# Packed low-rank products, split evictions and an early first load in a one-core decoder step

**Trace summary.** How to read it: one execution, slowest core, us unless ns; L and a number is a source line. 1 busy time by engine, 2 the same in 40 slices (tenths; PEclk the granted TensorE clock), 3 DMA queues, 4 the chain that set the end, 5 groups by cost and what they waited for, 6 DMA issues and landing times. The chain is left out here.

```text
span 4032.4 us, 71373 instructions
## 1 busy us (share of the span) xinstructions
PE 3333.9 (83%) x27000; PEld 1934.7 (48%) x27001; DVE 1586.6 (39%) x3166; ACT 1017.3 (25%) x1600; POOL 644.6 (16%) x502
## 2 busy tenths in 40 slices
PE   5599996799897593899997499996995875999864
PEld 1266653688887352333332246665984441333321
DVE  0210010576777585222222732002764853222226
ACT  0100021322321220344332100113662212433322
POOL 0000001332323023000000100000861321000001
PEclk8799987899998796999998789998997977999987
DMA  9754422112111636799996632216745446999995
GB/s 397 272 214 171 169 91 90 66 41 70 49 41 42 223 123 253 269 360 398 399 397 262 259 84 73 73 68 119 189 144 171 143 179 237 390 399 398 396 349 205
DMA packets 366497, 833.86 MB, mean 207 GB/s; under 512 B 35614, under 2 KB 123952, under 8 KB 360521
## 3 DMA queue, kind: packets, MB, share of 16 engines
q1 hardware_dynamic: 276876, 485.28, 35.4%
q0 software_dynamic: 61968, 244.44, 15.5%
q10 hardware_dynamic: 27408, 100.66, 6.4%
HBM read 667.97 MB, written 166.56 MB: 207 GB/s over the span
## 5 line engine op out<-in xcount | busy, mean ns | idle before, releaser
L2090 PE MATMUL moe_ps_h<-experts_w_in,moe_xT 128*64 x1472 | 656.2, 603 | 74.1 <-DVE moe_lane L2234 51.6
L2093 PE MATMUL moe_ps_h<-moe_lane,moe_xT 128*64 128x512 f32 x1472 | 656.4, 603 | 0.0
L2090 PEld LDWEIGHTS moe_ps_h<-experts_w_in,moe_xT 128*64 128x64 f32 x1472 | 199.4, 139 | 488.0 <-issue 488.0
L2090 PE MATMUL moe_ps_y<-experts_w_out,moe_hT 128*64 x768 | 344.3, 602 | 18.7 <-ACT moe_lane L2168 18.7
L2093 PE MATMUL moe_ps_y<-moe_lane,moe_hT 128*64 128x512 f32 x768 | 344.3, 602 | 0.0
L2168 ACT ACTIVATE moe_lane<-experts_w_in 128x1024 f32 x190 | 200.0, 1055 | 562.4 <-SPq L2005 222.2
L2688 PE MATMUL qkv_ps<-qkv_hh,projections_wr 128*128 128x352 f32 (+1 forms) x1152 | 336.4, 454 | 2.6 <-DVE projections_x L2621 2.6
L451 PE MATMUL mix_ps<-first_mix,first_wr 128*128 128x344 f32 x1152 | 333.4, 452 | 0.9 <-ACT mix_hT L487 0.9
L2234 DVE COPY moe_lane<-experts_w_in 128x1024 f32 x190 | 130.4, 696 | 441.9 <-SPq L2005 200.6
L2688 PEld LDWEIGHTS qkv_ps<-qkv_hh,projections_wr 128*128 128x128 f32 x1152 | 219.1, 191 | 116.5 <-DVE projections_x L2621 2.8
L451 PEld LDWEIGHTS mix_ps<-first_mix,first_wr 128*128 128x128 f32 x1152 | 218.8, 190 | 115.1 <-ACT mix_hT L487 1.1
(11 more groups left out here) (414 smaller groups left out, 5466.2 us busy)
## 6 DMA issues: line engine op xcount, KB each, us to landing
experts_w_in<-in_moe_w_in_dram SPq DMA_DIRECT2D x116, 2048.0 KB, 22.4
experts_w_out<-in_moe_w_out_dram POOLq DMA_DIRECT2D x58, 2048.0 KB, 13.9
ada_w<-in_ada_w_dram SPq DMA_DIRECT2D x32, 1536.0 KB, 21.6
moe_X<-t_xs_d ACTq DMA_DIRECT2D x52, 512.0 KB
t_proj_d<-mix_ev POOLq DMA_DIRECT2D x48, 516.0 KB
experts_w_in<-in_moe_w_in_dram ACTq DMA_DIRECT2D x6, 4096.0 KB, 13.7
t_ysl_d<-moe_y ACTq DMA_DIRECT2D x48, 512.0 KB, 7.3
wkv_raw<-t_proj_d SPq DMA_DIRECT2D x40, 516.0 KB
```

Of the source, the lines that this page charges most:

```text
L2090: ins = pe.matmul(out[column(0), half], lhsT[:, k, column(0)], rhs, start=start and i == 0, stop=stop and i == 1)
L2093: ins = pe.matmul(out[column(1), half], lhsT[:, k, column(1)], lane[:, q % LANE, i], start=start and i == 0, stop=stop and i == 1)
```

**Old kernel.**

| what | us |
|---|---|
| median of three runs (4024.27 to 4031.95) | 4030.71 |
| profiled execution, its own time | 4034.16 |
| profiled execution, span | 4032.4 |
| TensorE busy in the span | 3333.9 (83%) |
| VectorE, ScalarE, POOL busy | 1586.6, 1017.3, 644.6 |

**Computes.**

```python
xx = h_prev - h
xr, xw, xk, xv, xa, xg = [h + xx * mu[i] for i in range(6)]
r, k, v = xr @ w_rkv[0], xk @ w_rkv[1], xv @ w_rkv[2]      # 1024 -> 1024
w_log = -softplus(-(w0 + tanh(xw @ w1) @ w2)) - 0.5         # 1024 -> 64 -> 1024
a_lr = sigmoid(a0 + (xa @ a1) @ a2)                         # 1024 -> 64 -> 1024
g = sigmoid(xg @ g1) @ g2                                   # 1024 -> 160 -> 1024
```

**Change tried.** The low-rank part of `phase_mix` is written anew. The products of w and a with `w1` stand side by side in the two column halves of the array (output partitions 0 to 63 and 64 to 127), those with `w2` in its two row halves; the output of the latter goes by slices of 344 columns into four pairs of PSUM banks, ScalarE evicting w's and VectorE a's. For g, the 32 last rows of the hidden layer are summed in four column quarters, two pieces in each over the eight, and a product with a matrix `fold` of four stacked identities adds the four parts and writes the sum three times, so that the last 32 rows of `g2` are multiplied for three slices in three row quarters. The order of the mixed input 5's pieces in VectorE's list changes with it. `ada`, `part` and `hid2` move into dead buffers; `ev` has four places. SP loads the weights of w, a and g2 in one go. The buffer `mix[0]` becomes `lead`, which lives on into the recurrence: once it is dead and the first blocks of w and a are stored, SP loads the five tiles of head pair 0 into it (`load_raw`), while `phase_mix` is still at work. In `phase_qkv` ScalarE writes the queries' form and VectorE, after it, the other; the units rotate over three PSUM banks.

```diff
-        self.mix = self.sb("mix", [P, 2, KC, NT])
+        self.mix = (self.lead, self.sb("mix", [P, KC, NT]))
...
+        ada = ev[0:NC].rearrange("p a n -> p (a n)")[:, 0:2 * D]
+        part, hid2 = xx[:, 0, :], xx[:, 1, :]
...
             def _(sp):
-                for n, (g0, a1, a2, wid, _, _) in enumerate(LORA):
-                    if n:
-                        sp.wait_ge(s_g, g0)
-                    sp.dma_start(w1[:, :, 0:wid], ...); sp.dma_start(w2[0:min(wid, P), :], ...)
+                for x, (a1, a2) in enumerate((("rwkv_w1", "rwkv_w2"), ("rwkv_a1", "rwkv_a2"))):
+                    h = slice(64 * x, 64 * x + 64)
+                    sp.dma_start(w1[:, :, h], ...); sp.dma_start(w2[h, :], T[a2])
+                sp.dma_start(g2a[:], T["rwkv_g2"][0:P, :])
+                for x in range(3):
+                    sp.dma_start(g2b[32 * x:32 * x + 32, :], T["rwkv_g2"][P:160, :])
+                sp.wait_ge(s_f, 1)
+                sp.dma_start(w1[:], T["rwkv_g1"]...)
+                sp.wait_ge(s_evf[0], 16 * (NRKV // 2 + 1))
+                sp.wait_ge(s_evf[2], 16)
+                R.load_raw(sp, 0)
...
             def _(dve):
+                link(dve.tensor_reduce(fold[:, 0, :], ident[:]..., AX, ALU.add))
+                dve.tensor_copy(fold[:, 1:4, :], fold[:, 0:1, :].broadcast_to([P, 3, 32]))
...
+                dve.wait_ge(s_f, 1)
+                ready = 0
+                for n in range(NSL):
+                    o, x = divmod(n, 3)
+                    if n in (0, 12, 23):
+                        mixed(5, 5, ready)
+                        ready += 1
+                    if x == 0 and o >= 2:
+                        dve.wait_ge(s_evf[2 + o % 2], 16 * (o // 2))
+                    dve.wait_ge(s_wa, n + 1)
+                    dve.tensor_copy(ev[:, 2 + o % 2, x * SL:(x + 1) * SL], bank[2 * (n % 4) + 1][:, 0:SL]).then_inc(s_ae, 1)
+                for k in range(ready, KC):
+                    mixed(5, 5, k)
+                dve.wait_ge(s_f, 2)
+                dve.tensor_copy(part..., ps[1][:, :, 0:SL]).then_inc(s_gp, 1)
...
             def _(pe):
+                for k in range(KC):
+                    pe.wait_ge(s_mx, KC * 4 + k + 1)
+                    for b3 in range(3):
+                        for a in range(2):
+                            ins = pe.matmul(bank[b3][64 * a:64 * a + 64, 0:SL], w1[:, k, 64 * a:64 * a + 64], sl(mix[1 - a][:, k, :], b3), ...)
+                ins.then_inc(s_f, 1)
+                pe.wait_ge(s_hid, 2)
+                for n in range(NSL):
+                    o, b3 = divmod(n, 3)
+                    if n >= 4:
+                        pe.wait_ge(s_we, n - 3)
+                        pe.wait_ge(s_ae, n - 3)
+                    for a in range(2):
+                        h = slice(64 * a, 64 * a + 64)
+                        ins = pe.matmul(bank[2 * (n % 4) + a][:, 0:SL], w2[h, o * P:(o + 1) * P], sl(hid[h, :], b3), ...)
+                    ins.then_inc(s_wa, 1)
+                ... (g: 24 products of 128 rows, 24 of 32 rows in four column quarters, fold)
+                for o in range(KC):
+                    for b3 in range(3):
+                        pe.matmul(bank[3 * (o % 2) + b3][:, 0:SL], g2a[:, c], sl(hid, b3), start=True, stop=False)
+                    for b3 in range(3):
+                        h = slice(32 * b3, 32 * b3 + 32)
+                        ins = pe.matmul(bank[3 * (o % 2) + b3][:, 0:SL], g2b[h, c], sl(hid2[h, :], b3), start=False, stop=True)
+                    ins.then_inc(s_g2, 1)
...
             def _(act):
+                act.activation(three(hid[0:64, :]), ps[0][0:64, :, 0:SL], ACT.Tanh).then_inc(s_hid, 1)
+                act.activation(three(hid[64:P, :]), ps[0][64:P, :, 0:SL], ACT.Copy).then_inc(s_hid, 1)
+                for n in range(NSL):
+                    o, x = divmod(n, 3)
+                    if x == 0:
+                        act.wait_ge(s_evf[o % 2], 16 * (NRKV // 2 + o // 2))
+                    act.wait_ge(s_wa, n + 1)
+                    act.activation(ev[:, o % 2, x * SL:(x + 1) * SL], bank[2 * (n % 4)][:, 0:SL], ACT.Copy).then_inc(s_we, 1)
...
+    def load_raw(self, eng, c):
+        for i in (3, 1, 4, 0, 2):
+            eng.dma_start(self.lead[:, i, :], self.T["proj_d"][i, c * P:(c + 1) * P, :]).then_inc(self.s_raw, 16)
... (phase_wkv: load(0) at its start is gone; phase_qkv:)
+        turn = lambda u: (ps[0], ps[1], ps[0])[u % 3][:, (0, 0, 1)[u % 3], :]
...
-                    dve.wait_ge(s_xt, u + 1)
-                    for a in range(2):
-                        ins = dve.tensor_scalar(hh[:, a, k, ...], ps[u % 2][:, 0, :], ...)
+                    dve.wait_ge(s_hq, u + 1)
+                    dve.tensor_scalar(hh[:, 1, k, ...], turn(u), ...).then_inc(s_h, 1)
...
+                    act.wait_ge(s_xt, u + 1)
+                    act.activation(hh[:, 0, k, ...], turn(u), ACT.Identity, scale=..., bias=...).then_inc(s_hq, 1)
```

More of the change, by code:

```diff
@@ L313, in phase_mix @@
         with nc.Block() as block:
[L317 to L323, removed]
+            NRKV = 3 * KC
+            NSL = 3 * KC
+            bank = [ps[x // 3][:, x % 3, :] for x in range(6)] + [pm[:, x, :] for x in range(2)]
             @block.sync
@@ new lines, in _ @@
+                ins.then_inc(s_f, 1)
+                pe.wait_ge(s_fd, 1)
+                pe.wait_ge(s_gp, 1)
+                for b3 in range(3):
+                    ins = pe.matmul(bank[3 + b3][:, 0:SL], fold[:].rearrange("p a j -> p (a j)"), sl(part, b3), start=True, stop=True)
+                ins.then_inc(s_gs, 1)
+                pe.wait_ge(s_gh, 1)
+                for o in range(KC):
+                    c = slice(o * P, (o + 1) * P)
+                    if o == 1:
+                        pe.wait_ge(s_gh, 2)
+                    if o >= 2:
+                        pe.wait_ge(s_ge, o - 1)
+                    for b3 in range(3):
+                        pe.matmul(bank[3 * (o % 2) + b3][:, 0:SL], g2a[:, c], sl(hid, b3), start=True, stop=False)
+                    if o == 0:
+                        pe.wait_ge(s_gh, 2)
+                    for b3 in range(3):
+                        h = slice(32 * b3, 32 * b3 + 32)
+                        ins = pe.matmul(bank[3 * (o % 2) + b3][:, 0:SL], g2b[h, c], sl(hid2[h, :], b3), start=False, stop=True)
+                    ins.then_inc(s_g2, 1)
@@ new lines, in _ @@
+                act.wait_ge(s_sh, 1)
+                for n in range(NRKV):
+                    act.wait_ge(s_g, n + 1)
+                    if n >= 2:
+                        act.wait_ge(s_evf[n % 2], 16 * (n // 2))
+                    act.activation(three(ev[:, n % 2]), ps[n % 2][:, :, 0:SL], ACT.Copy).then_inc(s_e, 1)
+                act.wait_ge(s_f, 1)
+                act.activation(three(hid[0:64, :]), ps[0][0:64, :, 0:SL], ACT.Tanh).then_inc(s_hid, 1)
+                act.activation(three(hid[64:P, :]), ps[0][64:P, :, 0:SL], ACT.Copy).then_inc(s_hid, 1)
@@ L506 @@
+                act.activation(three(hid2), ps[1][:, :, 0:SL], ACT.Sigmoid).then_inc(s_gh, 1)
+                for o in range(KC):
+                    act.wait_ge(s_evf[o % 2], 16 * ((NRKV + KC) // 2 + o // 2))
+                    act.wait_ge(s_g2, o + 1)
+                    act.activation(three(ev[:, o % 2]), ps[o % 2][:, :, 0:SL], ACT.Copy).then_inc(s_ge, 1)
 class Steps:
@@ L2713, in _ @@
             def _(act):
+                act.wait_ge(s_m, 2)
+                for u in range(2 * KC):
+                    k, half = divmod(u, 2)
+                    act.wait_ge(s_xt, u + 1)
+                    act.activation(hh[:, 0, k, half * 512:half * 512 + 512], turn(u), ACT.Identity,
+                                   scale=mod[:, 1, k, NS:NC], bias=mod[:, 0, k, NS:NC]).then_inc(s_hq, 1)
                 for t in range(TT):
@@ L3086, in yoco_step @@
     with Recurrence(nc, T) as R:
-        with First(nc, T) as F:
+        with First(nc, T, R.lead) as F:
             phase_ada(nc, T, F)
```

162 lines of the change are left out of this document (85 added, 77 removed).

**Estimate beforehand.** TensorE was taken to set the low-rank part's pace (146.6 us). Savings of 54.7 there, 10.6 from head pair 0's tiles and 7 in the projections sum to 72.3 off 4030.7: 3959 us forecast, range 3944 to 3982.

**Effect.** New time over old: 0.9835, so faster.

| | before | after |
|---|---|---|
| median, us (lowest to highest, runs) | 4027.49 (4023.63 to 4031.95, 4) | 3960.89 (3952.13 to 3970.86, 4) |
| profiled execution (span) | 4034.16 (4032.4) | 3958.92 (3957.3) |

The ratio after to before is 0.9835, with a 95% interval of 0.9808 to 0.9862: 66.6 us less by the medians, 75.2 by the two profiled executions. Forecast were 3959 us, 72.3 less than 4030.71; the median before now holds a fourth execution and is 3.2 lower. One later execution of the changed kernel, in a slow state at a mean granted clock of 0.28, took 11548.19 us and is in no comparison.

The account below looks back on a forecast made before the run.

Parts of the forecast that it names:

- first product of w, a: Low-rank part: start 1.4 us later, waiting for a's mixed pieces, then 24 packs running together, 13.9 us.
- hidden tiles: Between the first and second products of w and a: two ScalarE activations one after the other, 2.8 us.
- second product, last slice: w and a: TensorE's 13.9 us becomes a wait for stores, 27 (ends 22 and 31), plus 0.6 for the last slice.
- g's first product: Low-rank part: 24 products, six column-quarter packs, four shape changes and 2.0 us lost to a low clock; 20.2 us.
- fold: Between g's products: VectorE copies 1032 columns, some waits, then three products; 3.2 us.
- g's second product: End of the low-rank part: eight blocks at 2.85 us with three row quarters run together; 22.8 us.
- head pair 0's tiles: Recurrence's start: tiles already there, so its first instruction moves from 693.31 to about 682.7; 10.6 us less.
- projections, to the first query product: Transposes with evictions split over three banks: 5.6 us less, 9.2 if TensorE gets 2.4 GHz; 7 taken.
- Rivals D and E: Low-rank part: row packs go in turn, 3972, chance 0.05 (D); packs in turn at 1.2 GHz, 4098, chance 0.04 (E).
- Rival A: Second product of w and a runs at 1.2 GHz: 31 us, 4 more, 3963 in all; chance 0.20.
- Rival C: Second product of w and a: stores set the pace, 45.6 us with the loads, 18.6 more, 3978; chance 0.10.
- B: Low clock stays to the end of the phase, through g's products: with A 39.5 more, about 3998; chance 0.06.

Follow-up runs that it names:

- experiment 6: Changed kernel with w's 24 first-product packs issued before a's, so column halves do not stand side by side; 3971.06 us, one execution.
- experiment 5: Changed kernel with each of the 24 packs of w and a's second product issued twice into the same banks; 3964.53 us, one execution.
- experiment 7: Changed kernel with the three products of g's last 32 rows all in the first row quarter, so in turn; 3977.17 us, one execution.
- experiment 1: Changed kernel with head pair 0's five early loads ordered behind VectorE's last eviction of a; median 3958.29 us, ratio 0.9821.
- experiments 3, 4: 3: changed kernel, loads after the stores, eight more store buffers, 3954.04 us; 4: the same, hidden tiles split between ScalarE and VectorE, 3945.73 us.
- experiment 2: Changed kernel with head pair 0's five loads back at the start of the recurrence; median 3964.03 us, ratio 0.9835.
- experiment 8: Two kernels against the changed one: projections' old evictions by VectorE from two banks, 3974.70 us; split evictions over two banks, 3978.25 us, one execution.

**Why the prediction was right.**

It forecast 3959 us, and 3960.89 was measured. By its own steps, in the profiled execution:

| step | forecast | measured |
|---|---|---|
| first product of w, a | 1.4 + 13.9 | 1.5 + 14.0 |
| hidden tiles | 2.8 | 2.3 |
| second product, last slice | 27.6 | 31.75 |
| g's first product | 20.2 | 20.3 |
| fold | 3.2 | 3.3 |
| g's second product | 22.8 | 21.8 |
| low-rank part | 91.9 (-54.7) | 95.0 (-51.6) |
| head pair 0's tiles | -10.6 | -10.4 |
| projections, to the first query product | -7 | -12.2 |
| sum | -72.3 | -74.2 (profiled -75.2) |

*The packs run together.* The unit price of 0.578 us, taken from two column halves at 512 columns and from attention's row halves, held for column halves (experiment 6), row halves (a pack each 0.58 us in experiment 5) and three row quarters (experiment 7). Rivals D and E are refuted. A block of g took 2.72 instead of 2.85: the quarters occupy 0.78 (0.578 and 0.2) and the 128-row products 1.93 (1.73 and 0.2), so a change of shape costs 0.2, as taken, and the 0.1 added for weight loads isn't there. The low clock at the start of g's first product cost 2.2 (9.41 - 7.21), against 2.0 forecast. The rule of the Trainium skill that was weighed ("TensorE: Matmul & The Clock Gate", Part 3, "Measured speedup vs the span model") would price the three quarters, as an estimate from its figure for three tiles, at 0.73 and with a change of shape at 0.93; the row has 0.78. The column quarters, six packs in two times 1.88 us (584.48 to 586.36), come to 3.76 with their changes of shape, where the rule, as an estimate from its figure for four tiles, gives 4.5 without them. The measurement decides: here these packs cost no more than one product.

*The step that was mis-sized: the second product.* 27.6 was taken, 31 was the upper end, 31.75 came. The prediction had the mechanism, a wait for stores in place of TensorE's work, and saw that the loads would come among them. Its own bound from the DMA engines' rate, with stores and loads one behind the other, was 2.5 + 24.6 + 1.7 = 28.8. It went below that, to 27, because the loads might stay behind the stores (21.5). They don't: they are issued among them, lengthen the buffers' turns from 3.0 to 6.1 us (experiment 1) to 7.9 to 11.4, and cost 6.1 to 7.4, near the 7.2 of their bytes. That was the first step that failed; it is 1.2 of the 4.15 between the sum's 27.6 and 31.75. By the same terms the change measured 2.8 to the first store (546.18), 26.1 to the end of the last wait for one (572.32) and 2.8 behind it. The rate was as assumed, 364 GB/s at a share of 0.95 for 365; the 26.1 are 1.5 over the 24.6, about 1.1 of it the time from the first issue (546.18) until the engines move data (547.25). The 1.7 behind became 2.8, because "three mixed pieces of 1.22 hide behind VectorE's waits" holds for two: the third, 1.28 us, stands in front of the last eviction (573.17). For the stores alone, 20.1 us for twelve against 17.4, the four buffers also left the engines short of work at times (a share of 0.87). With more buffers the product passes in 16.3 to 18.0 (experiments 3, 4), not because the stores are faster but because they end beside g's first product. No run moves the third mixed piece out of the way, so that its 1.3 us would be gained is not shown.

*Rival A* gave 31 for this product and 3963 for the whole, nearer than the forecast's own 27, but for another reason. The clock is 0.86 in the stretch, low behind the 6.05 us wait (0.50 from 560 to 565 us) and at the end, where TensorE stands again, and 13.9 us more of TensorE's work make the stage just 5.3 longer (experiment 5). Behind the 6.05 us wait TensorE was at 1.2 GHz (3.77 for 12 records), but that set the end of nothing there. That the array is cold after a wait for DMA is also what the Trainium skill says ("TensorE: Matmul & The Clock Gate", "HAM oscillation"), and the row agrees. *Rival C* named the right resource with too large a price: 45.6 against 31.75, because it took 242 to 248 GB/s where 364 were moved. *B*: from 584.48 on the products have their full speed.

*The tiles of head pair 0.* The forecast counted 10.6 gained, and the start moved so. That the loads cost 6 in the stage before was partly in its 27, not in this term; taken together they bring 2.3 at the recurrence's start (experiment 2).

*The projections* gave 12.2, not 7, and more than the upper end of 9.2. That end came with the condition "should TensorE be granted 2.4 GHz in it", and it was: the stretch gave 9.1. The "first key products gain too" had no number in the sum; they and what follows gave 3.1 in this profile, and nothing in three of the nine profiles with the same projections (experiment 8). This error of 5.2 and the second product's 4.15 have opposite signs; with g's 1.0 and the small terms the steps sum to 1.9 more gain than forecast, and the profiled execution came out 3.0 below its own forecast (3958.92 against 3961.9), 1.0 of it outside these steps. The nearness of 3959 to 3960.89 is in part this, and in part luck: the change's times lie between 3952 and 3971, and measured against the median before as it is now, the gain is 66.6, not 72.3.

**What to carry to other kernels.**

When an edit halves the compute of a stage whose output is stored, add up the bytes that must have landed before the last eviction, everything loaded among them included, at the DMA engines' full rate; then add what lies in front of the first store and behind the last wait, other work in the evicting engine's list too. A prefetch put beside such stores costs there nearly what it gives later (here 6 to 7 of 8.9): put it behind the last of them. Dead memory as further buffers does not make the stores shorter, it lets them end beside the next stage. And where an effect is smaller than the difference between two executions, read it in its stage.

**What the runs showed of the hardware.**

- Three row quarters, two row halves and two column halves of f32 products of 344 columns each take the time of one product, and a change of shape 0.2 us more.
- A store of 516 KB freed its buffer in 3.1 us with one other behind it, in 3.0 to 6.1 with four buffers in use (experiment 1), and in 7.9 to 11.4 beside five loads of its size (the change's third and fourth blocks of w and a).
- The DMA engines moved 364 GB/s at a share of 0.95 with stores and loads together.
- TensorE came up from 1.2 to 2.4 GHz during f32 transposes that stopped for 0.15 to 0.6 us after every three units (three banks), and did not in the one execution that stopped for 0.86 us after each pair (two banks). The 32 products behind them took 14.0 us in six executions and 17.0 in three.
- The same kernel had two stretches of attention at 1.00 in one execution and at 0.90 and 0.93 in another; attention took 6.8 us longer.
